# A transformer block kernel on eight cores: four buffers for the next tiles' x, earlier w_down conversions, and a tail shared with GpSimd

## The diff under test

Four things are changed. (1) The x of the next pass goes through four 256 KB buffers, in the last four columns of F0 and F1, with a semaphore each; loads run four chunks ahead of the squares, and the store of the first factor from Tt[7] is no longer waited for by the next load, only by the second factor's computation. (2) Six of the 32 w_down conversions are issued in the out stage of pass 0 (before: none), 22 in the gu stage (before: 24) and four in the dn stage (before: eight). (3) Four of the ten final additions (chunks 6, 7, 10 and 11) run on GpSimd. (4) The order of the final stores is 4, 3, 6, 5, 7.

```diff
--- before.py
+++ after.py
@@ -148,11 +148,12 @@
 
 STD_PLAN, STD_REST = std_plan()
 N_ACC = 3
+POOL_PAIRS = (3, 5)
 SEQ = [(par, j + dj) for j in range(0, 8, 2) for par in (0, 1) for dj in (0, 1)]
 GROUPS = [(kind, f) for f in range(STD_P, 22) for kind in ("g", "u")]
 NG = len(GROUPS)
 CONV_OUT_AT = [3, 4, 5, 7, 8, 9, 11, 12]
-N_CONV_GU = 24
+N_CONV_GU = 22
 
 
 STD_F = [list(range(STD_P)), list(range(STD_P - 1, -1, -1))]
@@ -244,11 +245,13 @@
         x1_back = [count(f"x1_back{i}") for i in range(8)]
         y_out = [count(f"y_out{i}") for i in range(8)]
         y_end = [count(f"y_end{i}") for i in range(8)]
-        chunk_in = {i: count(f"chunk_in{i}") for i in (4, 5, 6, 7, 9)}
+        chunk_in = {i: count(f"chunk_in{i}") for i in (4, 5, 6, 9)}
+        next_in = [count(f"next_in{i}") for i in range(4)]
         rs_io = [count(f"rs_io{i}") for i in range(2)]
         conv = [count(f"conv{i}") for i in range(4)]
+        gp = count("pool_done")
         consts_in, poolw_in, halo_in = count("consts_in"), count("poolw_in"), count("halo_in")
-        every = [mm, ac, dv, *unit_in, *x_in[0], *x_in[1], *x1_out[0], *x1_out[1], *x1_back, *y_out, *y_end, *chunk_in.values(), *rs_io, *conv,
+        every = [mm, ac, dv, gp, *unit_in, *x_in[0], *x_in[1], *x1_out[0], *x1_out[1], *x1_back, *y_out, *y_end, *chunk_in.values(), *next_in, *rs_io, *conv,
                  consts_in, poolw_in, halo_in]
         block = es.enter_context(nc.Block())
 
@@ -311,6 +314,10 @@
 
         def x1v2(n):
             return XG[:, 4 * n:4 * n + 4, :].bitcast(F32).rearrange("p (k a) b -> p k (a b)", a=2)
+
+        def nxb(i):
+
+            return f32v((F0, F1)[i // 2][:, 40 + 2 * (i % 2):42 + 2 * (i % 2), :])
 
         def mov(i):
             return f32v(F1[:, 2 * i:2 * i + 2, :])
@@ -845,12 +852,14 @@
                     if p == 0 and 1 <= n < 33:
                         t, kc = divmod(n - 1, KC)
                         out = sq_take("nx_sq", t, kc, lo=2)
-                        q.wait_ge(chunk_in[7].sem, chunk_in[7].at("nx", t, kc))
-                        act(AF.Square, out, Tt[7][:], ("nx_sq", t, kc))
+                        c = next_in[(n - 1) % 4]
+                        q.wait_ge(c.sem, c.at("nx", t, kc))
+                        act(AF.Square, out, nxb((n - 1) % 4), ("nx_sq", t, kc))
                     if p == 0 and 2 <= n < 34 and (n - 2) % KC == KC - 1:
                         t = (n - 2) // KC
                         q.wait_ge(mm.sem, mm.at("nx_stat", t, KC - 1))
-                        q.wait_ge(ac.sem, ac.n)
+                        if t == 1:
+                            q.wait_ge(rs_io[0].sem, rs_io[0].at("rs_out", 0))
                         rsqrt(("nx_stat", t), D, Tt[7][:], ("nx_rs", t))
 
             def evac_dn(p, par, i):
@@ -1229,7 +1238,8 @@
             for i in range(2 * N_ACC, KC):
                 if i + 1 < KC:
                     tail_scale(1, 1, i + 1)
-                tail_add(i)
+                if i // 2 not in POOL_PAIRS:
+                    tail_add(i)
 
 
         def gpsimd_program(q):
@@ -1322,6 +1332,8 @@
                 for h in range(2):
                     for i in range(8):
                         done(("out", p, h, i))
+                        if p == 0 and i % 3 == 0:
+                            conv_dn(3 * h + i // 3)
                 done(std_unit(p, 0, 0, 0), std_unit(p, 0, 0, 1))
                 for f in STD_F[1]:
                     done(std_unit(p, 1, f, 0), std_unit(p, 1, f, 1))
@@ -1331,14 +1343,14 @@
                     if n == NG - 1:
                         gone.add(("sums", p))
                     if p == 0 and n * N_CONV_GU // NG != (n + 1) * N_CONV_GU // NG:
-                        conv_dn(n * N_CONV_GU // NG)
+                        conv_dn(6 + n * N_CONV_GU // NG)
                 done(("gu", p, NG - 1))
                 for h in range(2):
                     for c in range(8):
                         for ch in range(3):
                             done(("dn", p, h, c, ch))
-                            if p == 0 and h == 0 and c < 4 and ch < 2:
-                                conv_dn(N_CONV_GU + 2 * c + ch)
+                            if p == 0 and h == 0 and c < 4 and ch == 0:
+                                conv_dn(6 + N_CONV_GU + c)
                         if h == 1 and c < 4:
                             add_y(p, 0, 2 * c)
                             add_y(p, 0, 2 * c + 1)
@@ -1346,6 +1358,11 @@
                             load_pw(1)
             for n in range(N_ACC):
                 add_y(1, 1, n)
+            for n in POOL_PAIRS:
+                for i in (2 * n, 2 * n + 1):
+                    q.wait_ge(dv.sem, dv.at("fs", 1, 1, i))
+                    q.wait_ge(x1_back[n].sem, x1_back[n].at("x1", n))
+                    q.tensor_tensor(out=x1v(i), in0=ffv(1, i), in1=x1v(i), op=ALU.add).then_inc(gp.sem, gp.tick(("y", i)))
 
 
         def sync_program(q):
@@ -1364,7 +1381,8 @@
                 q.dma_start(out=x1v2(n), in_=yT[3][:, 2 * n:2 * n + 2, :]).then_inc(c.sem, c.landed(("x1", n)))
 
             def store_y(n):
-                q.wait_ge(dv.sem, dv.at("y", 2 * n + 1))
+                done = gp if n in POOL_PAIRS else dv
+                q.wait_ge(done.sem, done.at("y", 2 * n + 1))
                 q.dma_start(out=yT[3][:, 2 * n:2 * n + 2, :], in_=x1v2(n)).then_inc(y_end[n].sem, y_end[n].landed(("y", n)))
 
             def load_chunk(t, kc, i, *ev):
@@ -1398,17 +1416,17 @@
                 for n in range(8):
                     store_x1(p, 1, n)
                 if p == 0:
+                    q.wait_ge(x1_out[0][7].sem, x1_out[0][7].at("x1", 0, 0, 7))
+                    q.wait_ge(dv.sem, dv.at("xf", 0, 0, KC - 1))
                     for n in range(32):
-                        if n == 0:
-                            q.wait_ge(dv.sem, dv.at("acc_out", "rs1", 0, 1))
-                            q.wait_ge(mm.sem, mm.at("rs1", 0, 1))
-                        else:
-                            q.wait_ge(ac.sem, ac.at("nx_sq", *divmod(n - 1, KC)))
-                        if n == 17:
+                        if n >= 4:
+                            q.wait_ge(ac.sem, ac.at("nx_sq", *divmod(n - 4, KC)))
+                        if n == 21:
                             q.wait_ge(ac.sem, ac.at("nx_rs", 0))
                             q.dma_start(out=rsd[0], in_=Tt[7][:]).then_inc(rs_io[0].sem, rs_io[0].landed(("rs_out", 0)))
-                            q.wait_ge(rs_io[0].sem, rs_io[0].at("rs_out", 0))
-                        load_chunk(2 + n // KC, n % KC, 7, "nx", n // KC, n % KC)
+                        c = next_in[n % 4]
+                        q.dma_start(out=nxb(n % 4), in_=xt[2 + n // KC][:, n % KC, :]).then_inc(
+                            c.sem, c.landed(("nx", n // KC, n % KC)))
                     q.wait_ge(ac.sem, ac.at("nx_rs", 1))
                     q.dma_start(out=rsd[1], in_=Tt[7][:]).then_inc(rs_io[1].sem, rs_io[1].landed(("rs_out", 1)))
                     q.wait_ge(dv.sem, dv.at("ff", 0, 0, FC - 1))
@@ -1429,7 +1447,7 @@
                     for n in range(KC):
                         q.wait_ge(dv.sem, dv.at("xg", 1, 1, n - 4) if n >= 4 else dv.at("xg", 1, 0, KC - 1))
                         load_chunk(3, n, (4, 5, 6, 9)[n % 4], "op", 1, n)
-            for n in range(N_ACC, 8):
+            for n in (4, 3, 6, 5, 7):
                 store_y(n)
             for n in range(8):
                 q.wait_ge(y_out[n].sem, y_out[n].at("y", 1, int(n < N_ACC), n))
```

## What the kernel has to compute

```python
h = rms_norm(x, ln_mix_pre)                     # the first norm
proj = jnp.einsum("bsd,de->bse", h, w_in)       # "in" stage
...                                             # conv and pooling give mixed
mix_out = jnp.einsum("bse,ed->bsd", mixed, w_out)      # "out" stage
x = x + rms_norm(mix_out, ln_mix_post)
hf = rms_norm(x, ln_ffn_pre)
g  = jnp.einsum("bsd,df->bsf", hf, w_gate)      # 2048 -> 5632
up = jnp.einsum("bsd,df->bsf", hf, w_up)
ff = jnp.einsum("bsf,fd->bsd", silu(g) * up, w_down)   # "dn" stage
x = x + rms_norm(ff, ln_ffn_post)               # the final additions
```

## Where the time went without the edit

| what | value |
|---|---|
| median of 3 runs | 2533.59 us (2531.66 to 2585.14) |
| the profiled execution, its own time | 2535.88 us |
| its span on the slowest core (core 5) | 2534.1 us |
| spans of the eight cores | 2521.4 to 2534.1 us |
| TensorE busy | 2443.1 us (96%) |
| VectorE, ScalarE, GpSimd busy | 1029.9, 642.7, 180.5 us |
| mean granted TensorE clock, all cores | 0.987 to 0.991 |
| conversion of w_down, a piece (x32) | 704 KB written, 18.3 us from issue to landing |
| load of an out unit; of a dn unit | 7.4 us; 6.6 us from issue to landing |

### Profiler output for the unedited kernel

The page is one execution under the profiler, slowest core; times in us unless marked ns, Lnnn a source line. Parts: engine busy times, 40 slices in busy tenths (PEclk is TensorE's granted clock), DMA queues, the critical chain, the costliest instruction groups (busy, mean ns, idle before and its releaser), DMA issues.

```text
span 2534.1 us, 31114 instructions; the slowest of 8 cores (2521.4 to 2534.1 us)
## 1 busy us (share of the span) xinstructions
PE 2443.1 (96%) x11576; PEld 1104.6 (44%) x11576; DVE 1029.9 (41%) x1559; ACT 642.7 (25%) x1188; POOL 180.5 (7%) x325
## 2 busy tenths in 40 slices
PE   5899999999979999999999999999999999999996
PEld 2344444444434444444444444444444444444442
DVE  4545537445435442111225553564455444300113
ACT  2333334122322331111113333431222222111111
POOL 0000000000000000101100000000000000000110
PEclk9999999999989999999999999999999999999998
DMA  9799568689987887986866634766454445344563
GB/s 212 145 127 126 141 212 172 128 128 147 143 132 121 148 138 165 215 242 182 234 132 125 133 67 183 219 147 117 89 94 84 84 87 94 115 172 157 174 209 99
DMA packets 70435, 369.75 MB, mean 146 GB/s; under 512 B 7696, under 2 KB 10000, under 8 KB 41872
## 3 DMA queue, kind: packets, MB, share of 16 engines
q0 software_dynamic: 47248, 302.53, 58.9%
q1 hardware_dynamic: 23040, 65.23, 8.4%
HBM read 496.19 MB, written 65.54 MB: 222 GB/s over the span
## 4 chain that ended last, share of the span: by engine, by line
PE 90%; DMA 5%; DVE 3%; issue 1%; ACT 1%; SPq 0%; DVEq 0%; ACTq 0%; POOLq 0%
PE bank L74 90%; DMA unit<-wd_bf 2%; DMA F<-xt 2%; DVE XG L86 1%; DMA tt<-xt 1%; DVE F L86 1%; ACT tt L77 1%; DMA rsd<-tt 0%; DVE F L80 0%; DVE unit L80 0%; DVE XG L80 0%; SPq L92 0%; ACT L77 0%; DVE tt L80 0%; DVEq L71 0%
## 5 line engine op out<-in xcount | busy, mean ns | idle before, releaser
L74 PE MATMUL bank<-XG,unit 128*128 128x512 bf16 x7840 | 1723.0, 380 | 27.1 <-ACT tt L77 16.3
L74 PEld LDWEIGHTS bank<-XG,unit 128*128 128x128 bf16 x7840 | 767.8, 98 | 961.6 <-issue 45.5
L77 ACT ACTIVATE tt<-bank 128x512 f32<-128x512 f32 (+2 forms) x591 | 350.7, 595 | 1331.0 <-PE bank L74 1192.1
L74 PE MATMUL bank<-F,unit 128*128 128x512 bf16 x3072 | 671.2, 380 | 7.0 <-DMA unit<-wd_bf 7.0
L74 PEld LDWEIGHTS bank<-F,unit 128*128 128x128 bf16 x3072 | 300.7, 98 | 371.6 <-issue 11.1
L80 DVE TENSOR_TENSOR tt<-tt 128x512 f32<-128x512 f32 (+1 forms) x120 | 83.0, 691 | 563.7 <-ACT tt L77 558.4
L80 DVE TENSOR_TENSOR bank<-bank,tt 128x512 f32<-128x512 f32 x152 | 106.3, 699 | 379.7 <-PE bank L74 378.6
L80 DVE TENSOR_TENSOR unit<-unit 128x1024 bf16<-128x1024 bf16 x304 | 196.1, 686 | 10.0 <-PE bank L74 2.1
L80 DVE TENSOR_TENSOR F<-bank,tt 128x512 bf16<-128x512 f32 x138 | 95.2, 691 | 118.3 <-PE bank L74 99.6
L77 ACT ACTIVATE F<-bank 128x512 f32<-128x512 f32 (+1 forms) x200 | 115.4, 577 | 85.6 <-PE bank L74 85.5
L92 POOL DMA_DIRECT2D unit<-wst_gu x92 | 48.7, 529 | 1047.7 <-PE bank L74 1047.7
(11 more groups left out here) (40 smaller groups left out, 396.8 us busy)
## 6 DMA issues: line engine op xcount, KB each, us to landing
unit<-wst_gu POOLq DMA_DIRECT2D x92, 1024.0 KB, 10.2
unit<-wd_bf POOLq DMA_DIRECT2D x64, 1024.0 KB, 6.6
unit<-wst_in POOLq DMA_DIRECT2D x32, 1024.0 KB, 11.7
unit<-wo_bf POOLq DMA_DIRECT2D x32, 1024.0 KB, 7.4
unit<-wd_bf POOLq DMA_DIRECT2D x32, 768.0 KB, 6.6
wd_bf<-wst_dn POOLq DMA_DIRECT2D x32, 704.0 KB, 18.3
F<-xt SPq DMA_DIRECT2D x32, 512.0 KB, 8.4
tt<-xt SPq DMA_DIRECT2D x64, 256.0 KB, 10.2
```

The costliest lines, as they stand in the source:

```text
L74: return self.engine.matmul(out, **kw) if self.engine is not None else Nothing()
L77: return self.engine.activation(**kw) if self.engine is not None else Nothing()
```

## A guess before measuring

TensorE, busy 96% of the span, was taken to bound the kernel. Gains of 17.7 (next x), 4 (conversions) and 1.5 (tail) less 2 of new waits sum to 21 us, giving 2512 us, range 2504 to 2522.

## On the chip

The edit hardly moved the run time (-0.44%).

The changed kernel takes 2523.4 us (median; the kernel before ran at 2536.5 us beside it). The ratio of the two is 0.9956, with a 95% interval of 0.994 to 0.9971: some 11 us faster, about half of the 21 us forecast, and just above the range of 2504 to 2522 us. Some executions of either kernel were disturbed by a lower granted clock on one die; the ratio leaves them out, and they lift the median of the kernel before.

A forecast was written before the change was run, and what follows sets the result against it.

The forecast's parts named there:

- Where the conversions stand: Out stage of pass 0: six moved conversions just fit at DMA share 0.72, with 2 us allowed for new waits.
- The worst case named in the prediction: Out stage: too little free DMA time for six conversions, 35 us of new waits, 2548 us; slower by over 2% 0.02.
- The clock: Paired groups: at granted clock 0.86, the 32 matmuls after the old wait run about 3.0 us too long.
- The next x: Middle of the paired groups: loads four groups ahead remove the serial chain's stall and slow matmuls, 17.7 us off.
- The dn stage: Pass 0: four conversions instead of eight in the queue of w_down loads take 4 us off 7.0 us of waits.
- The tail: After the last matmul: four additions leave VectorE's run, 2.4 us at most, taken as 1.5 us off.

## Looking back

### Why the prediction was right in direction and wrong in size

The forecast was 2512 us, range 2504 to 2522, as a sum of four terms: 17.7 us off by the buffers for the next x, 4 off in the dn stage, 2 lost to new waits for the moved conversions, 1.5 off in the tail. The changed kernel takes 2523.4 us, some 11 us off in place of 21. The direction and the mechanism of the largest gain were right. All four terms were mis-sized, and that of the tail had the wrong sign. The step that failed most clearly is the place for the six conversions: the mean of the DMA share and the headroom of another load were taken as room for them.

**The main cause of the outcome.** Four buffers for the next x take a stall out of the paired groups, and fewer conversions in the dn stage take out its waits for weights, but six w_down conversions in the out stage bring a new stall of 4.5 to 7.8 us, 5.9 in the mean of the cores. The std stage ends 8.5 us later (483.2 to 491.7 us); the 2.6 us beyond the stall are about what the lower clock behind it costs on the slowest core, 2.7. These 8.5 us eat nearly half of the gain (10.6 us in the paired groups and 9.1 around the dn stage). With the six conversions issued beside the paired groups instead, and all else as changed, the kernel took 2512.2 us (ratio 0.9924) where the changed kernel takes 2523.4 (0.9956). With the next x alone changed it took 2524.2 us (0.9966): the moved conversions and the shared tail together bring hardly anything beyond that (mean span of the cores 2517.6 us against 2518.2).

**Where the conversions stand (2 us allowed, 8.5 us measured).** The prediction gave a unit's load a headroom of four units of 7 us, 28 us, in which a conversion (18.3 us to landing) and a load behind it (7.4) would just fit. The load that came late took 26.1 us, near the 25.7 of that sum, but by chance: the conversion ahead of it was issued 6.4 us earlier and took 24.6 us. In the out stage the headroom held: on core 4 its loads took up to 19.7 us, and TensorE waited for none. In the std stage it did not hold. The 28 us were read from the out stage, while the load that came late was one of the std stage: issued at 416.78 us, it was needed when TensorE ran dry at 435.2, 18.4 us later. DMA issues on core 4 between 330 and 520 us (KB each, median us from issue to landing), with that one load as the last line, first before and then after:

```profile
unit<-wo_bf POOLq DMA_DIRECT2D x7, 1024.0 KB, 7.9
yT<-F SPq DMA_DIRECT2D x8, 512.0 KB, 10.4
...
unit<-wst_gu POOLq DMA_DIRECT2D x1, 1024.0 KB, 10.4
```

```profile
unit<-wo_bf POOLq DMA_DIRECT2D x7, 1024.0 KB, 11.9
yT<-F SPq DMA_DIRECT2D x8, 512.0 KB, 42.9
...
wd_bf<-wst_dn POOLq DMA_DIRECT2D x5, 704.0 KB, 20.1
...
unit<-wst_gu POOLq DMA_DIRECT2D x1, 1024.0 KB, 26.1
```

The load of the std unit went from 10.4 to 26.1 us. The out units' loads went from 7.9 to 11.9, and the stores of x from SyncE's queue, in which no conversion stands, from 10.4 to 42.9. So it is not only the place in GpSimd's queue: the DMA engines themselves were full there. The prediction read 0.72 for 150 us as room for six conversions, but most of the free part of that mean lay at its two ends. Core 4 before the change (us, PE PEld DVE ACT POOL, granted clock, DMA share, GB/s):

```profile
330.00:360.00 30.00, 29.84 (x137) 13.62 (x139) 5.55 (x9) 9.91 (x18) 2.11 (x4) 1.00 0.57 166
360.00:455.00 95.00, 93.74 (x429) 42.55 (x436) 65.76 (x102) 46.30 (x78) 4.75 (x9) 1.00 0.90 214
455.00:480.00 25.00, 24.08 (x109) 10.71 (x111) 11.59 (x18) 2.39 (x4) 1.05 (x2) 1.00 0.29 39
```

Of some 40 us of free time, 13 lay before 360 us and 18 after 455; only some 10 were left in the 95 us between, and from 410 to 420 us, where the load that came late was issued, the engines were full. In the changed kernel the two conversions issued on core 4 at 329.75 and 350.47 us landed after 12.9 and 13.6 us; the three at 364.50, 386.95 and 410.39 took 20.1, 24.0 and 24.6. The worst case named in the prediction, every conversion holding up a load of the out stage, 35 us in all, did not come: there was one wait, and for another stage's load. How much of the delay is queue order and how much is the share of the engines was not separated by a run.

**The clock (not counted on this side).** The prediction priced the slow matmuls after the old stall, but not those after a new one. After the 7.8 us of waiting the granted clock is 0.75 of full between 443 and 455 us (0.73 in the stretch of the wait itself), a mixture of the levels 1.2 and 2.4 GHz, and 16 matmuls took 3.57 and 2.92 us in place of twice 1.89: 2.7 us more.

**The next x (17.7 us foreseen, 9 us on the end).** On the core from which it was read the term was exact: the paired groups went from 506.0 to 488.2 us, 17.8 us. But that core was the slowest of its execution just because its stall was the longest, 14.7 us; on the other seven the stall was 4.4 to 10.3 us. The end is set by whichever core comes last, so taking out the stall brings the end down only to the next hindrance on another core. Taking every core's own stall and slow matmuls (its paired groups above 488.2 us) off its own span leaves 2520.8 us on the slowest, an estimate of 13.3 us less than 2534.1 and not 17.7; with this part alone the profiled span is 2519.8. The profiled execution before was also a long one: it took 2535.9 us, where most runs beside the experiment took 2530.4 to 2534.3. With this part alone the kernel became about 9 us faster, near the 10.6 us by which the paired groups shrink in the mean of the cores, less 1.8 lost in the dn stretch.

**The dn stage (4 us foreseen, 9.1 us measured).** Halving its conversions was thought to halve the waits. They vanished: 5.0 to 8.9 us of waiting for units of w_down before, none on any core after. That is 6.8 us in the mean. Most of the rest is the clock once more, which this term left out: on the slowest core before, 88 matmuls behind the longest wait took 20.76 us, about 1.7 too long by the 57.14 of the 264 that follow, at a granted clock of 0.92 (1078 to 1100 us).

```profile
1067.88 7.07 PE L74 MATMUL bank<-F,unit 128*128 128x512 bf16 x32 [1.81 <-DMA unit<-wd_bf]
1078.37 20.76 PE L74 MATMUL bank<-F,unit 128*128 128x512 bf16 x88 [3.42 <-DMA unit<-wd_bf]
1099.45 57.14 PE L74 MATMUL bank<-F,unit 128*128 128x512 bf16 x264 [0.32 <-DMA unit<-wd_bf]
```

With eight conversions left in the dn stage these waits stayed (5.1 to 8.5 us), with four they were gone in every kernel that was run. The term was 5.1 us too small, which hides most of the 6.5 us by which the out stage's was too small; that is luck.

**The tail (1.5 us gain foreseen, 1.7 us loss measured).** The prediction counted 2.4 us for the additions taken from VectorE, cut that to 1.5 because no row showed one on GpSimd, and put the loss on VectorE's other operations at nothing. While GpSimd adds, VectorE's operations take up to 1.75 us in place of 0.74; with GpSimd held back until VectorE is done, VectorE's are at 0.68 and 0.75 throughout and GpSimd's addition falls to 1.25 us from 1.64 to 3.26. With all ten additions on VectorE the tail is 22.5 us, with the split 24.3. The Trainium skill, on the page SBUF — State Buffer, section "Who interferes with whom", says that a VectorE instruction with two inputs in SBUF contends with a GpSimd instruction that reads SBUF, that the ports they share are an exclusive lock, and that the order of issue decides which of the two is blocked. Both kinds are at work here (each addition, and each scaling with its factor, reads two SBUF tiles), and the trace agrees: 0.74 us becomes 1.75, about one addition of GpSimd's (1.25) more, less some overlap, and GpSimd's addition grows too. The page GPSIMD Engine Reference of the Trainium skill, section "Elementwise — side-by-side cycle accounting", gives an f32 addition on GpSimd as 1.96 times VectorE's for 2,048 elements; here it is 1.25 to 0.68 us, 1.84 times, for 512.

**What the sum would have been.** With the measured means, +8.5 - 10.6 - 9.1 + 1.7 is -9.5 us, the change of the mean span (2527.2 to 2517.6); the ratio of 0.9956 puts the end at about 11 us less. Against the forecast, 7.1 us are missing from the next x, 6.5 from the conversions and 3.2 from the tail; 5.1 more came from the dn stage.

### What to carry to other kernels

A stall that differs from core to core is worth what the slowest core gains once every core's own stall is off its own span (13.3 us here, not 17.7), and less still if the profiled execution was a long one, since the core in the profile was picked for having the worst. Before transfers are moved into a stage, look at the DMA share in its busiest 10 or 20 us and not at its mean, and count the headroom of the very load that comes next in the stage behind it, which may have another prefetch distance. A few operations given to GpSimd beside a busy VectorE can cost more than they save when both read two SBUF tiles: here VectorE's run of the tail was 16.0 us with all ten additions and 17.7 with six.

### What the runs showed of the hardware

A DMA share of 0.90 to 0.96, on one core of 1.00, beside the paired groups was carried without any wait of TensorE (28 conversions there, 488.2 us on every core), while in the out and std stages, with the engines full from 360 to 443 us, a load that had 18.4 us took 26.1 and TensorE stood still: the share tells of trouble only beside the headroom. Not foreseen either was how even the cores become: with the conversions beside the paired groups, and no wait for weights left, the eight spans lie within 2.1 to 4.0 us of each other in each of the four runs, where the kernel before had 12.7 us in its profiled execution (2521.4 to 2534.1) and 5.8 to 12.2 in the eight undisturbed runs beside. Whether that placement with the ten additions on VectorE would be faster still is open.
